# Second attention, third row tile: block transposes on VectorE and sixteen DMAs in the place of TensorE's transposes

## The chip, the cores and the metric

One core of a Trainium2 chip runs the kernel. The time is device microseconds of one execution; before the change the median of three runs is 288.34 us (288.05 to 288.49). The profile is that of one execution, taken by the hardware profiler. Its engines are TensorE (PE, and PEld for its weight loads), VectorE (DVE), ScalarE (ACT), GpSimd (POOL) and SyncE (SP, here only a queue that issues DMAs).

## The reference

One decoder layer on 512 tokens of width 1024, in float32. A projection of the input feeds two causal attentions of eight heads each. The first picks its keys by an indexer's top 128. The second is a latent attention: queries and keys of width 96 and values of width 64 come from low-rank projections. Both are gated by silu of a part of the projection, joined, projected to 1024 columns, added to a scaled residual and normalised.

What the change touches, cut to its core:

```
s = (einsum('bthd,bshd->bhts', qn, k_nope) + einsum('bthr,bsr->bhts', qp, k_pe)) * scale
s = where(causal, s, -inf)
p = softmax(s, axis=-1)
o = einsum('bhts,bshd->bthd', p, v)
...
out = concatenate([o_a, o_b], axis=-1) @ w_out
x = layernorm(alpha * x + out)
```

## The kernel before, in words

The 512 tokens make four row tiles of 128. Both attentions take them in the order 3, 2, 1, 0 (`ORDER`, L82), so that the keys of a tile, which are causal, go from 512 down to 128. A **unit** `u` is one row tile and one head; there are 32 of the first attention, then 32 of the second (`unit`, L95). Units 32 to 39 are row tile 3 of the second attention, 40 to 47 row tile 2, 48 to 55 row tile 1 (the third in order, 256 keys), 56 to 63 row tile 0 (128 keys).

Each engine has its own program, and each runs through steps `u` written out by hand. Per unit of the second attention:

- TensorE makes the scores (L1425 to L1429) at step `u`. It may run two units ahead of the mask.
- VectorE scales and masks them into `probs` and takes the row's maximum (`mask_unit`, L1062). `probs` has four places, used in turn; a place comes free with the transposes of its unit.
- ScalarE takes the exponential with the row's sum (`exp_unit`, L812).
- Two steps later VectorE takes the reciprocal of the sum and multiplies the probabilities by it (`normalise_b`, L1104, lines L1109 and L1111).
- Three steps later (`T_LAG`) TensorE turns the unit by one transpose for each 128 keys (`transposes`, L1462, line L1467) into one of two PSUM banks, and ScalarE copies it to SBUF (`copy_probsT`, L830, line L834). The turned units of the last two row tiles lie in `short_b`, those of the first two in `probsT_b`.
- TensorE multiplies the turned probabilities with the values (`outputs`, L1470, line L1507), for all heads of a row tile at once; those of the last two row tiles (units 48 to 63) come together, five steps after the last unit. Each product is two instructions.

Between these, TensorE works off the output projection in small pieces (`out_products`, L1522, line L1546). After the products of units 48 to 63 only output products are left on it. VectorE gates each tile's result (`gate_obT`, L1114, line L1120), adds the residual (L1131) and does the LayerNorm of finished tiles (L1137 to L1158) at fixed steps.

SyncE's queue, at its end (L519 to L530), loads the residual rows of the first two tiles and then, for each row tile in order, waits for the two halves of its result, stores them (L526), and reloads the residual's place for the tile after the next (L529):

```
for i, m in enumerate(ORDER):

    for b, cols in enumerate(PIECES[i][0:2]):
        sp.wait_ge(y_ready, 2 * i + b + 1)
        sp.dma_start(out[m * P:(m + 1) * P, cols], y_of(i)[:, cols]).then_inc(stored, 16)
    if i + 2 < TT:
```

Other DMAs of this queue that matter here move data from 32 partitions of SBUF to 32 others: `turn` (L461, 256 KB each, four for queries and four for keys) and `place` (L486, four of 16 KB for the rotary key, four of 128 KB, in runs of 128 bytes, for the rotary queries). In front of `place` VectorE turns blocks of 32x32 (`qpe_blocks`, L1060, and L996).

Of the kernel before, what the change touches and what calls it, by code (L numbers as in the profile page):

```python
# [6 lines left out]
P = 128  # L7
# [19 lines left out]
def build(nc, x, xT, positions, pos_row, freqs, w_in, q_norm_g, w_uq, kv_norm_g, w_ukv, w_out, ln_g, ln_b, out):  # L27
# [52 lines left out]


    ORDER = [3, 2, 1, 0]  # L82
    HEADS = A_HEADS
    NU_A = TT * HEADS
    NU = 2 * NU_A
# [28 lines left out]
    def last_user(u):  # L114
        a, b = place_of(u)
        return max([w for w in range(u) if place_of(w)[0] < b and a < place_of(w)[1]], default=None)

    def sum_col(u):

        v, m, h, N = unit(u)  # L120
        return HEADS * (A_RANK.index(v) if v < TT else v) + h

# [1 line left out]
    G_AFTER = [turned_at(TURN_AT[i])[-1] for i in range(TT)]  # L124
    slots = []
    for u in range(NU):
        slots.append(u)
        for i in range(TT):
            if u == G_AFTER[i]:
                slots.append((i,))  # L130
# [11 lines left out]
    def sb(name, kib, shape, dt=f32):  # L142
        return nc.alloc_sbuf_tensor_at(name, shape, dt, offset=base + int(kib * 1024))
# [45 lines left out]
    kb_parts = sb("kb_parts", 114, [B_QK, B_HEADS, SEQ], f32r)  # L189
    qb_parts = sb("qb_parts", 0, [B_QK, B_HEADS, SEQ], f32r)  # L190
    PARTS_OF = NPASS - 2
    relu = sb("relu", 130, [P, 4, BANK])
    vb = sb("vb", 130, [P, TT, B_HEADS * V_DIM])
    idx_tok = sb("idx_tok", 138, [P, TT, N_IDX])
# [6 lines left out]
    probsT_b = [sb(f"probsT_b{j}", kib, [P, BANK]) for j, kib in enumerate((162, 164, 166, 168, 170, 172, 174, 176, 88, 90, 196, 198))]  # L201


    short_b = [sb(f"short_b{n}", kib, [P, unit(NU - 2 * HEADS + n)[3]]) for n, kib in
               enumerate([170 + n for n in range(HEADS)] + [88 + n / 2 for n in range(HEADS)])]

    probs = sb("probs", 16, [P, NPROBS, BANK])
    trig_tmp = sb("trig_tmp", 178, [P, 2, TT * FREQ_B])
# [8 lines left out]
    pos_i = sb("pos_i", 204, [P, TT], i32)  # L217
    freq_sb = sb("freq_sb", 204.25, [P, 2 + FREQ_B])
    kpe_blk = sb("kpe_blk", 204.5, [P, TT, ROPE_D])
    SQ = 32  # L220

    def wo_lo(k, half):
        return wo_lo_a[:, (C_OUT + 2 * k + half) % RING] if k < KT // 2 else wo_lo_b[:, k - KT // 2, half]
# [21 lines left out]
    with ExitStack() as ctx:  # L245
# [42 lines left out]
        scores_ready, masked_ready, probs_ready = sem("scores_ready"), sem("masked_ready"), sem("probs_ready")  # L288
        transposed, probsT_copied, probsT_copied_dve = sem("transposed"), sem("probsT_copied"), sem("probsT_copied_dve")
        pv_done = sem("pv_done")  # L290
        qb_hi_ready, qb_low_ready = sem("qb_hi_ready"), sem("qb_low_ready")
        kb_hi_ready, kb_low_ready = sem("kb_hi_ready"), sem("kb_low_ready")
        rinv_ready, normalised = sem("rinv_ready"), sem("normalised")
# [77 lines left out]
        def wait_copied(eng, u):  # L371

            n = sum(by_dve(w) for w in range(u + 1))
            if by_dve(u):
                eng.wait_ge(probsT_copied_dve, n)
            else:
                eng.wait_ge(probsT_copied, u + 1 - n)

        def copy_free(eng, u):

            if u < NU_A:
                if last_user(u) is not None:
                    eng.wait_ge(pv_done, HEADS * (last_user(u) // HEADS + 1))
                return probsT[u][:, :]
            if u >= NU - 2 * HEADS:

                eng.wait_ge(pv_done, HEADS * (u // HEADS - 1))
            elif u >= NU_A + len(probsT_b):
                eng.wait_ge(pv_done, HEADS * ((u - len(probsT_b)) // HEADS + 1))
            return probsT_of(u)  # L390

        def probsT_of(u):

            n = u - (NU - 2 * HEADS)
            return short_b[n][:, :] if n >= 0 else probsT_b[(u - NU_A) % len(probsT_b)][:, 0:unit(u)[3]]

        def oT_src(i, b):
# [31 lines left out]
        def _(sp):  # L429
# [91 lines left out]
                sp.dma_start(x_res[:, i, :], x[m * P:(m + 1) * P, :]).then_inc(xres_loaded[i], 16)  # L521
            for i, m in enumerate(ORDER):

                for b, cols in enumerate(PIECES[i][0:2]):
                    sp.wait_ge(y_ready, 2 * i + b + 1)
                    sp.dma_start(out[m * P:(m + 1) * P, cols], y_of(i)[:, cols]).then_inc(stored, 16)  # L526
                if i + 2 < TT:
                    m2 = ORDER[i + 2]
                    sp.dma_start(x_res[:, i, :], x[m2 * P:(m2 + 1) * P, :]).then_inc(xres_loaded[i], 16)  # L529
# [159 lines left out]
        def _(act):  # L689
# [140 lines left out]
            def copy_probsT(u):  # L830
# [2 lines left out]
                dst = copy_free(act, u)  # L833
                act.activation(dst, ps_pT[:, slot_of[u] % 2, 0:N], ACT.Copy).then_inc(probsT_copied, 1)  # L834

            def copy_oT_hi(i, b):
                if i == 0 and b == 0:
                    act.wait_ge(wo_hi_ready, 2 * KT)
                if i >= 2 and b == 0:
                    act.wait_ge(out_ps_ready, 2 * (i - 1))  # L840
                if b == 0:
                    act.wait_ge(o_ps_read, TURN_RANK.index(i) + 1)
                else:
                    act.wait_ge(ob_ps_read, i + 1)
                act.activation((oT0, oT1)[i % 2][:, 0, 4 * b:4 * b + 4, :], oT_src(i, b), ACT.Copy).then_inc(oT_hi_ready, 1)
# [7 lines left out]
            for u in range(NU + T_LAG):  # L853

                if A_HALF_AT <= u < NU:
                    exp_unit(u)
                for w in turned_at(u):
                    if not by_dve(w):
                        copy_probsT(w)
                i, j = divmod(u - NU_A, HEADS)  # L860
                for t in range(1, TT - 1):
                    if u == HIGH_AT[t]:
                        copy_oT_hi(t, 0)
                if 2 <= u < A_HALF_AT:
                    exp_unit(u)
                for m in range(TT):
                    if u == VB_AT[3 * m + 2]:
                        copy_vb(m)
                if u == HIGH_AT[0]:
                    copy_oT_hi(0, 0)  # L870
                for t in range(TT):
                    if u == TURN_AT[t]:
                        turn_gate(t)
                if 0 < i < TT - 1 and j == OT_AT + 1:
                    copy_oT_hi(i - 1, 1)
                if u == NU:
                    copy_oT_hi(TT - 1, 0)
# [11 lines left out]
        def _(dve):  # L889
# [172 lines left out]
            def mask_unit(u):  # L1062
                v, m, h, N = unit(u)
                a = v < TT
                bias = spans[m - 1] if a and m > 0 else causal[:, SEQ - N:SEQ]
                scale = (A_DIM if a else B_QK) ** -0.5
                dve.wait_ge(scores_ready, u + 1)
                if u == 0:
                    dve.wait_ge(bias_ready, 1)
                if u >= NPROBS:  # L1070
                    dve.wait_ge(transposed, slot_of[u - NPROBS] + 1)
                V.tensor_tensor_reduce(out=probs[:, u % NPROBS, 0:N], in0=ps_s[:, u % 2, 0:N], in1=bias, scale=-scale,  # L1072
                                       scalar=3.0e38, op0=ALU.add, op1=ALU.min,
                                       accum_out=neg_max[:, u % 8:u % 8 + 1]).then_inc(masked_ready, 1)
# [29 lines left out]
            def normalise_b(u):  # L1104


                N, c = unit(u)[3], sum_col(u)
                dve.wait_ge(probs_ready, u + 1)
                V.reciprocal(rinv[:, u % 8:u % 8 + 1], row_sum[:, c:c + 1]).then_inc(rinv_ready, 1)  # L1109
                dve.wait_ge(rinv_ready, u - NU_A + 1)  # L1110
                V.tensor_scalar(probs[:, u % NPROBS, 0:N], probs[:, u % NPROBS, 0:N], rinv[:, u % 8:u % 8 + 1], None,  # L1111
                                ALU.mult).then_inc(normalised, 1)

            def gate_obT(i):  # L1114

# [52 lines left out]
            for u in range(NU):  # L1168
# [3 lines left out]
                    row_sums_a(1)  # L1172
                if u >= 2:
                    mask_unit(u)
                for w in turned_at(u):
                    if by_dve(w):
                        copy_probsT(w)
# [45 lines left out]
        def _(pe):  # L1223
# [238 lines left out]
            def transposes(u):  # L1462
                v, m, h, N = unit(u)
                bank = slot(slot_of[u])
                pe.wait_ge(*((probs_ready, u + 1) if u < NU_A else (normalised, u - NU_A + 1)))
                for j in range(m + 1):
                    ins = nc.tensor.transpose(bank[:, j * P:(j + 1) * P], probs[:, u % NPROBS, j * P:(j + 1) * P], ident[:, :])  # L1467
                ins.then_inc(transposed, 1)

            def outputs(u):  # L1470
# [27 lines left out]
                for w in range(u - (2 * HEADS if v == NPASS - 1 else HEADS) + 1, u, 2):  # L1498
                    v, m, h, N = unit(w)
                    i = v - TT  # L1500
                    if h == 0:
                        pe.wait_ge(*((o_ps_read, TURN_RANK.index(A_RANK[i]) + 1) if i < 2 else (ob_ps_read, i - 1)))
                    for a in range(2):
                        wait_copied(pe, w + a)
                    for j in range(m + 1):
                        for a in range(2):
                            ins = mm(ps_o[A_DIM * a:A_DIM * (a + 1), i % 2, h // 2 * P:(h // 2 + 1) * P],  # L1507
                                     vb[:, j, (h + a) * V_DIM:(h + a + 1) * V_DIM],
                                     probsT_of(w + a)[:, j * P:(j + 1) * P], start=(j == 0), stop=(j == m))
                            if j == m:  # L1510
                                ins.then_inc(pv_done, 1)

# [40 lines left out]
            for u in range(NU + PV_LAG):  # L1553
# [8 lines left out]
                if 0 <= u - OUT_AT[2] < 6:  # L1562
                    out_products(2, 4 * (u - OUT_AT[2]), 4 * (u - OUT_AT[2] + 1))
                for w in turned_at(u):
                    transposes(w)
                for n, at_u in enumerate(VB_AT):
                    if u == at_u:
                        values_b(n)
# [77 lines left out]
```

## Time and profile before

| | |
|---|---|
| median of three runs | 288.34 us (288.05 to 288.49) |
| span of the profiled execution | 285.9 us |
| time of the profiled execution itself | not listed; the runs' median is 2.4 us above the span |
| TensorE busy | 278.0 us (97% of the span) |
| VectorE busy | 233.5 us (82%) |
| GpSimd busy | 180.8 us (63%) |
| ScalarE busy | 149.0 us (52%) |
| mean granted TensorE clock | 0.992 |

The span runs from the first to the last instruction. Busy TensorE time is modelled at the ends of matmuls, which are pipelined: what one costs is read from the start of one to the start of the next. A chain of waits is followed back from the last instruction, at each step to what released it. In a timeline the columns are start, duration, engine, line, operation, operands and count; brackets hold the idle time in front and what ended it. A small q behind an engine's name means its sequencer.

### The profile page before, as it was taken

Reading aid. Unit: us, or ns where it says so; the run is one execution under the profiler, and the core shown is the slowest. Engines: PE = TensorE matmul, PEld = TensorE weight load, DVE = VectorE, ACT = ScalarE, POOL = GpSimd, SP = SyncE. Lnnn points to the kernel's source line nnn. Section 1 sums busy time; section 2 is a strip of 40 time slices with the busy share of each in tenths; the row PEclk is TensorE's granted clock in tenths of the full one; section 3 lists DMA queues with packets and bytes.
Section 4 is the critical chain, followed back from the end, with each engine's and each line's share of the span. In section 5 each row is a group of like instructions: output and inputs, shape, how many; then the busy total and the mean of one; then the engine's idle time right before and its main releaser. Section 6 shows DMA issues by size and latency. Waiting matters only on the chain.

```text
span 285.9 us, 5206 instructions
## 1 busy us (share of the span) xinstructions
PE 278.0 (97%) x1704; PEld 233.5 (82%) x1704; DVE 233.5 (82%) x536; ACT 149.0 (52%) x352; POOL 180.8 (63%) x196
## 2 busy tenths in 40 slices
PE   8999999999999999999999999999999999999990
PEld 8999987778888888888888888885778788888890
DVE  2899599899999999999984798669695968786375
ACT  4764444585433367225178696777765754542000
POOL 5798966333089999999935993875799923010012
PEclk9999999999999999999999999999999999999996
DMA  7966652222604288221228753827900000404012
GB/s 250 345 190 194 177 179 73 76 73 72 150 3 144 73 203 240 74 73 39 73 72 213 234 146 81 217 70 252 340 4 2 0 3 1 147 0 149 2 73 73
DMA packets 20090, 34.20 MB, mean 120 GB/s; under 512 B 6656, under 2 KB 9216, under 8 KB 19808
## 3 DMA queue, kind: packets, MB, share of 16 engines
q1 hardware_dynamic: 19488, 33.57, 39.8%
q10 hardware_dynamic: 576, 0.29, 0.4%
q8 instruction: 14, 0.23, 0.4%
q14 instruction: 12, 0.10, 0.1%
HBM read 26.52 MB, written 2.10 MB: 100 GB/s over the span
## 4 chain that ended last, share of the span: by engine, by line
PE 97%; DVE 1%; DVEq 0%; issue 0%; POOL 0%; POOLq 0%
PE ps L1229 52%; PE ps L1546 16%; PE ps L1467 6%; PE ps L1429 5%; PE ps L1488 3%; PE ps L1507 3%; PE ps L1411 2%; PE ps L1244 2%; PE ps L1414 2%; PE ps L1338 1%; PE ps L1364 1%; PE ps L1448 1%; PE ps L1519 1%; PE ps L1347 0%; PE ps L1321 0%; DVEq L245 0%
## 5 line engine op out<-in xcount | busy, mean ns | idle before, releaser
L566 POOL TENSOR_TENSOR w_lo<-w_raw,w_hi 128x512 fp32r<-128x512 f32 (+3 forms) x62 | 83.3, 1366 | 24.7 <-ACT w_hi L708 23.9
L708 ACT ACTIVATE w_hi<-w_raw 128x512 fp32r<-128x512 f32 (+3 forms) x62 | 35.9, 589 | 56.0 <-PE ps L1229 53.5
L815 ACT ACTIVATE probs<-probs,small 128x512 f32<-128x512 f32 (+3 forms) x64 | 35.7, 558 | 23.0 <-DVE small L1072 22.5
L1546 PE MATMUL ps<-wo_hi,oT 128*128 128x512 f32 (+1 forms) x144 | 45.5, 388 | 0.0
L1229 PE MATMUL ps<-w_hi,x_lo 128*128 128x512 f32 (+2 forms) x128 | 45.0, 357 | 0.0
L1229 PE MATMUL ps<-w_lo,x_hi 128*128 128x512 f32 (+2 forms) x128 | 44.9, 356 | 0.0
L1229 PE MATMUL ps<-x_hi,w_hi 128*128 128x512 f32 x96 | 38.1, 396 | 0.0
L1229 PE MATMUL ps<-x_hi,w_lo 128*128 128x512 f32 x96 | 37.4, 390 | 0.0
L1229 PE MATMUL ps<-x_lo,w_hi 128*128 128x512 f32 x96 | 37.4, 390 | 0.0
L1229 PE MATMUL ps<-w_hi,x_hi 128*128 128x512 f32 (+1 forms) x92 | 34.8, 378 | 0.0
L1546 PEld LDWEIGHTS ps<-wo_hi,oT 128*128 128x128 f32 x144 | 25.9, 189 | 5.1 <-issue 0.2
L1467 PE MATMUL ps<-ident,probs 128*128 128x128 f32 x160 | 28.3, 274 | 0.0
L647 POOL TENSOR_TENSOR small<-small 128x1 f32<-128x1 f32 x4 | 3.8, 949 | 36.4 <-DVE small L1142 36.4
L1467 PEld LDWEIGHTS ps<-ident,probs 128*128 128x128 f32 x160 | 19.8, 140 | 7.9 <-issue 4.2
L1229 PEld LDWEIGHTS ps<-w_hi,x_lo 128*128 128x128 f32 x128 | 24.1, 188 | 2.5
L1229 PEld LDWEIGHTS ps<-w_lo,x_hi 128*128 128x128 f32 x128 | 24.1, 188 | 2.5
L1029 DVE MATCH_REPLACE8 score<-small,score 128x256 f32<-128x256 f32 (+2 forms) x48 | 25.5, 541 | 0.0
L1026 DVE MAX8 small<-score 128x8 f32<-128x256 f32 (+2 forms) x48 | 23.5, 545 | 0.0
L1072 DVE CUSTOM_DVE_ANT_0 probs<-ps,causal 128x128 f32<-128x128 f32 (+3 forms) x40 | 17.8, 445 | 6.8 <-PE ps L1429 4.9
L1229 PEld LDWEIGHTS ps<-x_hi,w_hi 128*128 128x128 f32 x96 | 18.0, 188 | 4.9 <-ACT w_hi L708 0.7
L1229 PEld LDWEIGHTS ps<-x_lo,w_hi 128*128 128x128 f32 x96 | 18.0, 188 | 3.8
L1229 PEld LDWEIGHTS ps<-x_hi,w_lo 128*128 128x128 f32 x96 | 18.0, 188 | 3.5
(185 smaller groups left out, 622.8 us busy)
## 6 DMA issues: line engine op xcount, KB each, us to landing
w_raw<-in_w_in SPq DMA_DIRECT2D x20, 512.0 KB, 3.7
kaT_swap<-kaT SPq DMA_DIRECT2D x8, 256.0 KB, 3.8
w_raw<-in_w_out SPq DMA_DIRECT2D x4, 512.0 KB, 4.0
wo_early<-in_w_out SPq DMA_DIRECT2D x4, 512.0 KB, 4.9
wo_raw_b<-in_w_out SPq DMA_DIRECT2D x4, 512.0 KB, 5.4
x_res<-in_x SPq DMA_DIRECT2D x4, 512.0 KB, 7.0
x_raw<-in_xT SPq DMA_DIRECT2D x3, 512.0 KB, 6.4
out_y<-y SPq DMA_DIRECT2D x6, 256.0 KB, 2.0
```

Source lines behind the costliest of these rows:

```text
L566: pool.tensor_tensor(w_lo[:, s, 0:n], w_raw[:, s, 0:n], w_hi[:, s, 0:n], ALU.subtract).then_inc(w_lo_ready, 1)
L708: act.activation(dst, w_raw[:, s, 0:n], ACT.Copy).then_inc(w_hi_ready, 1)
L815: act.activation(probs[:, u % NPROBS, 0:N], probs[:, u % NPROBS, 0:N], ACT.Exp, bias=neg_max[:, u % 8:u % 8 + 1], scale=-1.0, accum_out=ro ...
L1026: step(V.max(top8[:, 8 * j:8 * j + 8], sc))
L1029: step(V.match_replace(out=sc, in_to_replace=top8[:, 8 * j:8 * j + 8], in_values=sc, imm_value=TAKEN))
L1072: V.tensor_tensor_reduce(out=probs[:, u % NPROBS, 0:N], in0=ps_s[:, u % 2, 0:N], in1=bias, scale=-scale, scalar=3.0e38, op0=ALU.add, op1=A ...
L1229: ins = mm(dst, a, b, start=start and j == 0, stop=stop and j == len(pairs) - 1)
L1429: ins = mm(ps_s[:, b, 0:N], qbT[:, h, t], kbT[:, h, 0:N], start=True, stop=True)
L1467: ins = nc.tensor.transpose(bank[:, j * P:(j + 1) * P], probs[:, u % NPROBS, j * P:(j + 1) * P], ident[:, :])
L1488: ins = mm(oa_bank(v)[A_DIM * a:A_DIM * (a + 1), h // 2 * P:(h // 2 + 1) * P], va[:, j, (h + a) * A_DIM:(h + a + 1) * A_DIM], probsT[w + 2 ...
L1507: ins = mm(ps_o[A_DIM * a:A_DIM * (a + 1), i % 2, h // 2 * P:(h // 2 + 1) * P], vb[:, j, (h + a) * V_DIM:(h + a + 1) * V_DIM], probsT_of(w ...
L1546: ins = mm(out_ps(i, b), oT[i % 2][:, o, k, :], w[:, wcols], start=first, stop=final)
```

## The change

For the eight units of the third row tile (`TURNED`, units 48 to 55) the transposes on TensorE and ScalarE's copies fall away. VectorE takes only the reciprocal. ScalarE multiplies the probabilities by it, in place, two steps after the exponential (`scale_b`). A step later VectorE transposes each unit's 128x256 in blocks of 32x32 into `turn_st` (`turn_blocks`), grouped by which quarter of the 128 keys a block belongs to. When all eight units are there, SyncE issues 16 DMAs that carry block (a, c) from partitions 32a of `turn_st` to partitions 32c of `turn_pT`, 64 KB each, 2 KB to a partition. They stand in its queue after the reload that follows the stores of row tile 3, and before the stores of row tile 2. TensorE waits for all 16 before the first value product of the row tile, and reads its moving operand from `turn_pT` as four runs of 32. `turn_st` and `turn_pT` lie where `probsT_b` 4 to 7 and 0 to 3 lie; VectorE and SyncE wait for the value products that read these. `short_b` holds only the last row tile.

```
+    SQ = 32
+    TURNED = 2 * TT - 2
+    def by_blocks(u):
+        return unit(u)[0] == TURNED
...
     for u in range(NU):
-        slots.append(u)
+        if not by_blocks(u):
+            slots.append(u)
...
+    NB = (ORDER[TURNED % TT] + 1) * P // SQ // 4
+    turn_st = sb("turn_st", 170, [P, 4, HEADS, NB, SQ])
+    turn_pT = sb("turn_pT", 162, [P, 4, HEADS, NB, SQ])
...
             for i, m in enumerate(ORDER):
+                if i == 1:
+                    sp.wait_ge(blocks_turned, HEADS)
+                    sp.wait_ge(pv_done, NU_A + 2 * HEADS)
+                    for c in range(4):
+                        for a in range(4):
+                            sp.dma_start(turn_pT[SQ * c:SQ * (c + 1), a], turn_st[SQ * a:SQ * (a + 1), c]).then_inc(blocks_placed, 16)
...
+            def scale_b(u):
+                N, n = unit(u)[3], u % HEADS
+                act.wait_ge(sums_b_ready, n + 1)
+                act.activation(probs[:, u % NPROBS, 0:N], probs[:, u % NPROBS, 0:N], ACT.Copy,
+                               scale=rinv[:, n:n + 1]).then_inc(scaled_b, 1)
...
                 if A_HALF_AT <= u < NU:
                     exp_unit(u)
+                if by_blocks(u - NORM_LAG):
+                    scale_b(u - NORM_LAG)
                 for w in turned_at(u):
-                    if not by_dve(w):
+                    if not by_dve(w) and not by_blocks(w):
                         copy_probsT(w)
...
-                if u >= NPROBS:
+                if by_blocks(u - NPROBS):
+                    dve.wait_ge(blocks_turned, (u - NPROBS) % HEADS + 1)
+                elif u >= NPROBS:
                     dve.wait_ge(transposed, slot_of[u - NPROBS] + 1)
...
                 dve.wait_ge(probs_ready, u + 1)
+                if by_blocks(u):
+                    V.reciprocal(rinv[:, u % 8:u % 8 + 1], row_sum[:, c:c + 1]).then_inc(sums_b_ready, 1)
+                    return
...
+            def turn_blocks(u):
+                N, h = unit(u)[3], u % HEADS
+                dve.wait_ge(scaled_b, h + 1)
+                if h == 0:
+                    dve.wait_ge(pv_done, NU_A + HEADS)
+                V.transpose(turn_st[:, :, h].rearrange("p c j t -> p j c t"),
+                            probs[:, u % NPROBS, 0:N].rearrange("p (j c t) -> p j c t", c=4, t=SQ)).then_inc(blocks_turned, 1)
...
                 if u >= 2:
                     mask_unit(u)
+                if by_blocks(u - T_LAG):
+                    turn_blocks(u - T_LAG)
...
-                    for a in range(2):
-                        wait_copied(pe, w + a)
+                    if v == TURNED:
+                        if h == 0:
+                            pe.wait_ge(blocks_placed, 16 * 16)
+                    else:
+                        for a in range(2):
+                            wait_copied(pe, w + a)
                     for j in range(m + 1):
                         for a in range(2):
+                            pT = turn_pT[:, :, h + a, j] if v == TURNED else probsT_of(w + a)[:, j * P:(j + 1) * P]
...
                 for w in turned_at(u):
-                    transposes(w)
+                    if not by_blocks(w):
+                        transposes(w)
```

## Rows read from the trace of the kernel before

**Rows 1.** The page's chain that ended last, share of the span by engine.

```profile
PE 97%; DVE 1%; DVEq 0%; issue 0%; POOL 0%; POOLq 0%
```

**Rows 2.** Busy time by stretch: stretch, its length, PE, PEld, DVE, ACT, POOL.

```profile
236.50:247.40 10.90, 10.90 (x63) 9.24 (x62) 10.07 (x35) 5.91 (x19) 2.36 (x2) 1.00 0.13 48
247.40:257.30 9.90, 9.90 (x54) 8.12 (x53) 7.72 (x33) 4.93 (x18) 1.01 (x1) 1.00 0.18 54
```

**Rows 3.** Timeline of TensorE: a unit's transposes, the last value products.

```profile
247.20 0.38 PE L1467 MATMUL ps<-ident,probs 128*128 128x128 f32 x2
247.41 0.39 PE L1429 MATMUL ps<-kbT,qbT 96*128 96x128 f32 x2
...
259.20 2.84 PE L1507 MATMUL ps<-short_b,vb 128*64 128x128 f32 x48
```

**Rows 4.** The chain in order of time, near the end: start, length, engine, line.

```profile
262.04 16.93 PE ps L1546 x96
279.00 0.43 DVE y_last L1131
```

**Rows 5.** Timeline of VectorE around the last unit of the third row tile.

```profile
244.43 0.15 DVE L1109 RECIPROCAL small<-small 128x1 f32<-128x1 f32 x1
244.62 0.35 DVE L1111 TENSOR_SCALAR probs<-probs,small 128x256 f32<-128x256 f32 x1
244.89 0.28 DVE L1072 CUSTOM_DVE_ANT_0 probs<-ps,causal 128x128 f32<-128x128 f32 x1
245.10 0.08 DVE L1072 DVE_READ_ACCUMULATOR2_ANT small<- 128x1 f32 x1
...
246.15 0.28 DVE L1072 CUSTOM_DVE_ANT_0 probs<-ps,causal 128x128 f32<-128x128 f32 x1
```

**Rows 6.** The tile qpe_blk: block transposes, ns min/median/max, first and last start.

```profile
L1060 DVE STREAM_TRANSPOSE qpe_blk<-qpe_tok x4: 404/405/441, 174.1 to 175.2; 128x256 f32<-128x256 f32 x4
```

**Rows 7.** Timeline of ScalarE: exponential, copy of a turned unit, scaling by a column.

```profile
245.21 0.40 ACT L815 ACTIVATE probs<-probs,small 128x128 f32<-128x128 f32 x1 [0.83 <-DVE small L1072]
...
245.81 0.38 ACT L834 ACTIVATE short_b<-ps 128x256 f32<-128x256 f32 x1
...
281.26 0.51 ACT L883 ACTIVATE y_last<-y_last,small 128x256 f32<-128x256 f32 x1 [17.79 <-POOL small L647]
```

**Rows 8.** Timeline of SyncE's queue: start, time over all issues of the row.

```profile
71.33 3.12 SPq L461 DMA_DIRECT2D qT_turned<-qT  x4
...
155.07 3.03 SPq L486 DMA_DIRECT2D kbT<-kpe_blk  x4
...
175.95 4.18 SPq L486 DMA_DIRECT2D qbT<-qpe_blk  x4
...
194.05 1.75 SPq L516 DMA_DIRECT2D wo_raw_b<-in_w_out  x4
...
246.25 0.43 SPq L529 DMA_DIRECT2D x_res<-in_x  x1
258.90 0.99 SPq L526 DMA_DIRECT2D out_y<-y  x2
```

**Rows 9.** SyncE's issues by line: count, ns min/median/max, first and last start.

```profile
L461 SPq DMA_DIRECT2D qT_turned<-qT x4: 582/613/1188, 71.3 to 73.3; - x4
...
L486 SPq DMA_DIRECT2D kbT<-kpe_blk x4: 601/655/988, 155.1 to 157.5; - x4
L486 SPq DMA_DIRECT2D qbT<-qpe_blk x4: 585/628/1817, 176.0 to 179.5; - x4
```

**Rows 10.** DMA issues of two stretches: count, KB each, median us to landing.

```profile
out_y<-y SPq DMA_DIRECT2D x2, 256.0 KB, 2.2
...
kbT<-kpe_blk SPq DMA_DIRECT2D x4, 16.0 KB, 3.3
```

**Rows 11.** Busy time by stretch after TensorE's last product; granted clock third from last.

```profile
279.00:281.00 2.00, 0.00 (x0) 0.00 (x0) 1.90 (x6) 0.00 (x0) 0.56 (x1) 1.00 0.00 0
281.00:283.00 2.00, 0.00 (x0) 0.00 (x0) 1.96 (x4) 0.51 (x1) 0.89 (x2) 0.58 0.00 0
```

More of the change, by code:

```diff
@@ L201, in build @@
     probsT_b = [sb(f"probsT_b{j}", kib, [P, BANK]) for j, kib in enumerate((162, 164, 166, 168, 170, 172, 174, 176, 88, 90, 196, 198))]
-    short_b = [sb(f"short_b{n}", kib, [P, unit(NU - 2 * HEADS + n)[3]]) for n, kib in
-               enumerate([170 + n for n in range(HEADS)] + [88 + n / 2 for n in range(HEADS)])]
+    short_b = [sb(f"short_b{n}", 88 + n / 2, [P, unit(NU - HEADS + n)[3]]) for n in range(HEADS)]
     probs = sb("probs", 16, [P, NPROBS, BANK])
@@ L219, in build @@
     kpe_blk = sb("kpe_blk", 204.5, [P, TT, ROPE_D])
-    SQ = 32
     def wo_lo(k, half):
@@ L290, in build @@
         pv_done = sem("pv_done")
+        sums_b_ready, scaled_b, blocks_turned, blocks_placed = (sem("sums_b_ready"), sem("scaled_b"), sem("blocks_turned"),
+                                                                sem("blocks_placed"))
         qb_hi_ready, qb_low_ready = sem("qb_hi_ready"), sem("qb_low_ready")
@@ L376, in wait_copied @@
             else:
-                eng.wait_ge(probsT_copied, u + 1 - n)
+                eng.wait_ge(probsT_copied, u + 1 - n - sum(by_blocks(w) for w in range(u + 1)))
         def copy_free(eng, u):
@@ L384, in copy_free @@
                 return probsT[u][:, :]
-            if u >= NU - 2 * HEADS:
-                eng.wait_ge(pv_done, HEADS * (u // HEADS - 1))
+            if u >= NU - HEADS:
+                eng.wait_ge(pv_done, NU_A + 2 * HEADS)
             elif u >= NU_A + len(probsT_b):
@@ L392, in probsT_of @@
         def probsT_of(u):
-            n = u - (NU - 2 * HEADS)
+            n = u - (NU - HEADS)
             return short_b[n][:, :] if n >= 0 else probsT_b[(u - NU_A) % len(probsT_b)][:, 0:unit(u)[3]]
@@ L1108, in normalise_b @@
                 dve.wait_ge(probs_ready, u + 1)
+                if by_blocks(u):
+                    V.reciprocal(rinv[:, u % 8:u % 8 + 1], row_sum[:, c:c + 1]).then_inc(sums_b_ready, 1)
+                    return
                 V.reciprocal(rinv[:, u % 8:u % 8 + 1], row_sum[:, c:c + 1]).then_inc(rinv_ready, 1)
-                dve.wait_ge(rinv_ready, u - NU_A + 1)
+                dve.wait_ge(rinv_ready, u - NU_A + 1 - (HEADS if u >= (TURNED + 1) * HEADS else 0))
                 V.tensor_scalar(probs[:, u % NPROBS, 0:N], probs[:, u % NPROBS, 0:N], rinv[:, u % 8:u % 8 + 1], None,
                                 ALU.mult).then_inc(normalised, 1)
+            def turn_blocks(u):
[5 more added lines that the diff above has]
+                            probs[:, u % NPROBS, 0:N].rearrange("p (j c t) -> p j c t", c=4, t=SQ)).then_inc(blocks_turned, 1)
             def gate_obT(i):
@@ L1464, in transposes @@
                 bank = slot(slot_of[u])
-                pe.wait_ge(*((probs_ready, u + 1) if u < NU_A else (normalised, u - NU_A + 1)))
+                pe.wait_ge(*((probs_ready, u + 1) if u < NU_A else
+                             (normalised, u - NU_A + 1 - (HEADS if u >= (TURNED + 1) * HEADS else 0))))
                 for j in range(m + 1):
@@ L1502, in outputs @@
                         pe.wait_ge(*((o_ps_read, TURN_RANK.index(A_RANK[i]) + 1) if i < 2 else (ob_ps_read, i - 1)))
-                    for a in range(2):
-                        wait_copied(pe, w + a)
+                    if v == TURNED:
[4 more added lines that the diff above has]
+                            wait_copied(pe, w + a)
                     for j in range(m + 1):
                         for a in range(2):
+                            pT = turn_pT[:, :, h + a, j] if v == TURNED else probsT_of(w + a)[:, j * P:(j + 1) * P]
                             ins = mm(ps_o[A_DIM * a:A_DIM * (a + 1), i % 2, h // 2 * P:(h // 2 + 1) * P],
-                                     vb[:, j, (h + a) * V_DIM:(h + a + 1) * V_DIM],
-                                     probsT_of(w + a)[:, j * P:(j + 1) * P], start=(j == 0), stop=(j == m))
+                                     vb[:, j, (h + a) * V_DIM:(h + a + 1) * V_DIM], pT, start=(j == 0), stop=(j == m))
                             if j == m:
```

## The prediction

> **What bounds the kernel now.** I read the chain that ended last first: TensorE holds 97% of it [rows 1]. That share is an average over stages, so I looked at the two stretches that hold the third row tile of the second attention. In 236.50 to 247.40 us and 247.40 to 257.30 us TensorE is busy for the whole stretch at granted clock 1.00, while VectorE has 0.83 and 2.18 us to spare (10.90 less 10.07, 9.90 less 7.72), ScalarE five each [rows 2]. So an instruction taken from TensorE here should come off the end, as long as VectorE keeps up and TensorE isn't made to wait later. From 262.04 us, behind the last value products, the chain is nothing but TensorE until VectorE takes the last residual at 279.00 [rows 4]. What delays the value products that start at 259.20 [rows 3] delays the end by as much. That start is the point that I follow.
>
> **The change part by part.** The sum is made against the profiled execution: its span is 285.9 us, the median of the three runs 288.34, and no time of its own is listed for it; the 2.4 us between are taken as constant. A measurement of this kernel can tell about 0.2% (0.58 us) from no change.
>
> *TensorE loses 16 transposes* (8 units of two). A pair holds the stream from 247.20 to 247.41 [rows 3]: 0.21 us a unit, 1.7 us in all. Nothing else goes from its stream, so it would come to the value products at 259.20 - 1.7 = 257.5. If nothing waited, the time would be 288.34 - 1.7 = 286.6.
>
> *VectorE* loses the scaling. Around the last such unit the reciprocal starts at 244.43, the scaling at 244.62, the next mask at 244.89: 0.46 us, of which the reciprocal's 0.15 stays, so 0.31 goes [rows 5]. It gains a block transpose of 128x256, 0.40 us in the trace, four of them starting within 1.1 us, so 0.36 each [rows 6]. A wash: 0.05 us a unit, at most 0.3 us over the five between the last stall and the place that matters. The cover is that slack of 0.83 us. Its new wait for ScalarE has the residual and LayerNorm work of row tile 3 queued behind it. The mask of four units later now waits for the block transpose in place of TensorE's; it was issued a step earlier on the same engine, so that ends on time.
>
> *ScalarE* loses a copy of 128x256 (0.38 us), gains a scaling of the same size. The only scaling by a column on it takes 0.51 us, the lower bound is the copy's 0.38: 0 to 0.13 us a unit, I take the upper [rows 7]. Five idle microseconds a stretch cover eight of these [rows 2]; without them the block transposes would be late by up to 8 x 0.13 = 1.0 us.
>
> *SyncE gains two waits and 16 DMAs*, 64 KB each, from 32 partitions of SBUF to 32 others. They come between the reload of x_res and the stores of row tile 2. When may the first go? Before it stand two stores and that reload, whose issue starts at 246.25 and takes 0.43 us [rows 8]: 246.7. The last block transpose stands behind the mask that starts at 246.15; in this mask's form the next instruction starts 0.21 us later (244.89 to 245.10) [rows 5], so with 0.40 behind that it is 246.8, less a little for the earlier TensorE: 246.7 too. ScalarE's scaling for it stands behind an exponential that starts at 245.21; with 0.40 and 0.51 us that gives 246.1, in time [rows 7]. I take 246.7.
>
> Then the pitch. Sixteen issues on one queue are a sum, whatever the engines behind them do. Four loads of 512 KB from HBM went out in 1.75 us, 0.44 each. Three batches of four of this very form (32 partitions to 32, SBUF to SBUF) took 3.03, 3.12 and 4.18 us, so 0.76, 0.78 and 1.05 each [rows 8]. Their shortest issues are 0.58 to 0.60 us, but each batch has one of 0.99 to 1.82 [rows 9]. So the price lies between 0.44 (another kind of source) and 1.05 (1,024 pieces to a DMA); a batch of this form without its long issue would be about 0.63. I take 0.76, that of the batch with the smallest transfers, being nearest to 64 KB.
>
> The fifteenth pitch ends at 246.7 + 15 x 0.76 = 258.1, where the last issue starts. To landing, 256 KB stores of this stretch took 2.2 us, the 16 KB moves 3.3 in a fuller queue [rows 10]; I take 2.2. All sixteen have landed at 260.3.
>
> TensorE needs them at 257.5, for the value products of this row tile stand first, those of the last row tile behind them, then all remaining output products. It waits 2.8 us, and starts 260.3 - 259.2 = 1.1 us later than before. The 1.7 us saved are eaten, and 1.1 more. Queued behind SyncE's issues are the stores of row tile 2, which go at 258.90 before [rows 8], and a reload for the last row tile, whose last residual starts at 279.00 [rows 4]: the sixteen are out by 258.9, so they cost nothing.
>
> The Trainium skill, page "DMA: Bandwidth & Descriptors", section "Issuing engines are not separate DMA queues", says that the time a sequencer takes to start a DMA is usually small beside the DMA itself. By that rule the sixteen would go out nearly together, land well before 257.5, and the sum would be 286.6. The rows above disagree: 0.6 us and more to issue, against 2.2 to land.
>
> *The value products* read their moving operand in four runs of 32 elements, 2 KB apart. No row has such an operand. Between nothing and a doubling: the 32 products of this tile of the 48 that take 2.84 us [rows 3] would add 1.9 us. I take nothing, since their number and columns stay.
>
> **The rivals.**
> - *Hidden.* The queue's long issues come from the bulk in flight around those batches. With small transfers the pitch falls to 0.63: 246.7 + 9.5 + 2.2 = 258.4, 0.8 us sooner than before: 287.5. At 0.44 the last issue starts at 253.3, the data lie there before 257.5, and the time is 286.6. For it: the shortest issues. Against: in all three batches a long one occurs, and here a 512 KB reload is just ahead. It turns to faster once the pitch is under 0.65. This is the case on the other side.
> - *Break-even.* A pitch between 0.65 and 0.72 puts the landing within 0.6 us of 259.2: 288.3. The saving on TensorE is then a wait of the same length; the change moves the transposes but doesn't shorten anything.
> - *The clock falls.* After its last product at 278.97 [rows 4] TensorE's granted clock is 1.00 to 281.00 and 0.58 on average over the next two microseconds [rows 11]: 16% of them at its full level (2.4 GHz), the rest at half (1.2 GHz). So it fell some 2.3 us after the work ended, the engine idle in between. A wait of 2.8 us could bring this about in mid-kernel. If the first 48 products then run at half speed, 2.84 us more at the most; with half of it as a lower bound the time is 289.4 + 1.4 to 2.8 = 290.8 to 292.2. The Trainium skill's page "TensorE: Matmul & The Clock Gate", section "HAM oscillation — how this bites in real kernels", tells of this for waits on DMA data. The trace before has no such wait in mid-kernel to confirm it.
> - *The strided operand* at double price: 289.4 + 1.9 = 291.3. No row speaks for it.
>
> **How the numbers follow.** Forecast (pitch 0.72 to 1.05): 0.40, 289.4 us. Hidden: 0.26, 286.6 to 287.7. Break-even: 0.21. Clock: 0.10. Strided operand: 0.03. Faster by over 0.2% is the hidden case, 0.26; within it the break-even case, 0.21; slower the other three, 0.53. Low end 287.1: between the stall-free pitch and all hidden, where a third of that case is cut. High end 291.9: it takes in most of the clock case and a pitch of up to about 0.9; a pitch of 1.05 (landing 264.7, 293.8 us) stays out. The likeliest case alone, slower, runs from 288.9 to 291.5.
>
> **What would show it.** In the profile after: no transposes of TensorE's between 231 and 249 us for this row tile; the stretch from there to the value products 1.7 us shorter; SyncE's queue with 16 issues in one row from about 246.7, and their total over 16 the pitch; TensorE idle before the value products, released by a DMA; granted clock still 1.00 behind it. If TensorE isn't idle there, the pitch was under 0.6 and the forecast is wrong. If it is idle and the first issue comes after 247.5, VectorE or ScalarE was late and my term for the start was wrong, not the pitch. If the 48 products take over 3.2 us, it is the operand or the clock, which the granted clock tells apart.

## The result and the profile after

| | before | after |
|---|---|---|
| median of six runs each | 288.19 us (287.77 to 288.68) | 286.28 us (286.06 to 286.88) |
| ratio of the medians, 95% interval | | 0.9935 (0.9921 to 0.9948) |
| span of the profiled execution | 285.9 us | 284.5 us |
| its own time | not listed | 286.27 us |
| mean granted TensorE clock | 0.992 | 0.994 |

The kernel is faster by 1.9 us (1.5 to 2.3 by the interval) where I had forecast 1.1 slower. The time lies outside the range, below its low end.

The two traces are not quite in step. The last product of the input projection starts at 152.45 before and at 152.55 after (one row each, in this order), 0.10 later, long before the change:

```profile
152.45 0.39 PE L1229 MATMUL ps<-x_lo,w_hi 128*128 128x512 f32 x1
152.55 0.39 PE L1268 MATMUL ps<-x_lo,w_hi 128*128 128x512 f32 x1
```

In the traces below, of kernels that are alike up to there, it starts between these times and 153.55. "Like for like" means that this start-up offset against the changed kernel or the one before is taken off.

First what TensorE does. Page of the changed kernel, the busy times and the chain that ended last:

```profile
PE 276.5 (97%) x1688; PEld 232.0 (82%) x1688; DVE 232.6 (82%) x536; ACT 149.2 (52%) x352; POOL 180.6 (63%) x196
...
PE 97%; DVE 1%; DVEq 0%; issue 0%; POOL 0%; POOLq 0%
```

The share is that of [rows 1], with 1.5 us less of busy TensorE time (278.0 to 276.5). The chain in order of time, near the end (start, length, engine, what and line, count):

```profile
257.76 2.84 PE ps L1552 x48
260.60 16.89 PE ps L1590 x96
```

These answer to the value products of [rows 3] and the output products of [rows 4]: the 48 products take 2.84 us as before, and the end moves with their start, 259.20 to 257.76. That is 1.44 us sooner, 1.54 like for like. The timeline of TensorE (columns as in [rows 3]), where a unit of the third row tile used to be transposed, and ahead of the value products:

```profile
246.51 1.08 PE L1590 MATMUL ps<-wo_hi,oT 128*128 128x512 f32 x4
247.43 0.27 PE L1507 MATMUL ps<-ident,probs 128*128 128x128 f32 x1
...
256.55 1.17 PE L1590 MATMUL ps<-wo_hi,oT 128*128 128x512 f32 x4
257.76 1.97 PE L1552 MATMUL ps<-turn_pT,vb 128*64 128x128 f32 x32
259.53 1.07 PE L1552 MATMUL ps<-short_b,vb 128*64 128x128 f32 x16
```

The pairs of transposes are gone; the single one left belongs to the last row tile. No bracket with idle time stands at 257.76. The 32 products with the strided operand start within 259.53 - 257.76 = 1.77 us, 55 ns each, and the 48 together take the 2.84 us of before.

SyncE's queue, by its timeline (columns as in [rows 8]) and by the tile `turn_pT` (as [rows 9], with the landing times):

```profile
243.96 1.60 SPq L542 DMA_DIRECT2D out_y<-y  x2
245.60 0.44 SPq L545 DMA_DIRECT2D x_res<-in_x  x1
246.18 10.06 SPq L539 DMA_DIRECT2D turn_pT<-turn_st  x16
257.34 1.00 SPq L542 DMA_DIRECT2D out_y<-y  x2
```

```profile
L539 SPq DMA_DIRECT2D turn_pT<-turn_st x16: 562/590/592, 246.2 to 255.6; - x16
...
DMA to landing us min/median/max: 2.0/2.0/3.2
```

All sixteen issues take 0.56 to 0.59 us and none is long, unlike each of the three batches of [rows 9]. The pitch is (255.65 - 246.18)/15 = 0.63. The last one, begun at 255.65, has landed 1.97 later, at 257.62: 0.14 us ahead of the value products. The stores behind the sixteen go out at 257.34 instead of 258.90.

VectorE and ScalarE around the last two units (timelines, columns as in [rows 5, 7]) and the block transposes by tile:

```profile
243.85 0.15 DVE L1136 RECIPROCAL small<-small 128x1 f32<-128x1 f32 x1
243.93 0.27 DVE L1098 CUSTOM_DVE_ANT_0 probs<-ps,causal 128x128 f32<-128x128 f32 x1
...
244.12 0.44 DVE L1148 STREAM_TRANSPOSE turn_st<-probs 128x256 f32<-128x256 f32 x1
244.49 0.71 DVE L1195 SCALAR_TENSOR_TENSOR y<-y,small,lnb 128x512 f32<-128x512 f32 x1
...
244.64 0.49 ACT L855 ACTIVATE probs<-probs,small 128x256 f32<-128x256 f32 x1
...
L1148 DVE STREAM_TRANSPOSE turn_st<-probs x8: 439/441/443, 231.6 to 245.7; 128x256 f32<-128x256 f32 x8
```

The reciprocal holds VectorE 0.08 us to the next start (243.85 to 243.93), where reciprocal and scaling held it 0.46 [rows 5]; the block transpose holds it 0.37 (244.12 to 244.49). A wash. ScalarE's scaling takes 0.49 us. By stretch (columns as in [rows 2]) both still have room and TensorE has none:

```profile
231.90:246.10 14.20, 14.20 (x109) 12.13 (x108) 12.22 (x43) 8.01 (x25) 2.29 (x2) 1.00 0.06 21
246.10:257.50 11.40, 11.40 (x59) 9.05 (x58) 9.97 (x37) 5.22 (x21) 1.01 (x1) 1.00 0.56 160
```

VectorE is idle 1.98 and 1.43 us in them, ScalarE over 6 in each; the granted clock is 1.00 in both.

### The profile page after: what moved, and what is told of

Read it like the earlier page. It is cut to its first block, busy times and chain, and to the rows that moved or that the text cites. A ratio compares the mean times of both kernels' runs of the same rounds, so it can differ in the third digit from the quotient of the medians.

```text
span 284.5 us, 5173 instructions
## 1 busy us (share of the span) xinstructions
PE 276.5 (97%) x1688; PEld 232.0 (82%) x1688; DVE 232.6 (82%) x536; ACT 149.2 (52%) x352; POOL 180.6 (63%) x196
## 4 chain that ended last, share of the span: by engine, by line
PE 97%; DVE 1%; DVEq 0%; issue 0%; POOL 0%; POOLq 0%
PE ps L1268 53%; PE ps L1590 16%; PE ps L1507 6%; PE ps L1468 5%; PE ps L1528 3%; PE ps L1552 3%; PE ps L1450 2%; PE ps L1453 2%; PE ps L1283 2%; PE ps L1377 1%; PE ps L1403 1%; PE ps L1487 1%; PE ps L1563 1%; PE ps L1386 0%; PE ps L1360 0%; DVEq L253 0%
## 5 line engine op out<-in xcount | busy, mean ns | idle before, releaser
L1507 PE MATMUL ps<-ident,probs 128*128 128x128 f32 x144 | 25.2, 275 | 0.0
L1507 PEld LDWEIGHTS ps<-ident,probs 128*128 128x128 f32 x144 | 17.5, 140 | 6.9 <-issue 4.2
```

## Experiments

The theory behind all of them: the gain is the sixteen transposes taken from TensorE, and it is kept only because sixteen issues in a row end just before the data are needed. The rivals: that the queue and its pitch don't matter here, or that the gain comes from elsewhere (VectorE, ScalarE). Before ran beside them with medians of 288.50 us (first four) and 288.32 us (last three).

**Twice the issues for the same bytes.**

```
-sp.dma_start(turn_pT[SQ * c:SQ * (c + 1), a], turn_st[SQ * a:SQ * (a + 1), c]).then_inc(blocks_placed, 16)
+for h in (slice(0, 4), slice(4, 8)):
+    sp.dma_start(turn_pT[SQ * c:SQ * (c + 1), a, h], turn_st[SQ * a:SQ * (a + 1), c, h]).then_inc(blocks_placed, 16)
...
-pe.wait_ge(blocks_placed, 16 * 16)
+pe.wait_ge(blocks_placed, 16 * 32)
```

> The changed kernel with each of the 16 DMAs cut in two by heads: 32 issues of 32 KB, the same bytes. Theory (issues are a flat sum of 0.633 us each, and the landing of the last is what the value products wait for): first issue at 246.2, last at 246.2 + 31 x 0.633 = 265.8, landed at 267.8, value products 10.1 us later than the 257.76 of the changed kernel, so 286.3 + 10.1 = 296.4 us; with the granted clock falling in the wait 1.4 to 2.8 us more. Rival of the forecast (every batch of four has a long issue, 0.76 on average): landed at 271.8, 300 us. Rival (the transfers, not their issues, set the landing): bytes unchanged, time unchanged at 286.3.

Measured: 298.62 us (one run). The tile `turn_pT` and TensorE's timeline of this kernel:

```profile
L540 SPq DMA_DIRECT2D turn_pT<-turn_st x32: 562/591/598, 246.7 to 266.3; - x32
...
L1553 PE MATMUL ps<-turn_pT,vb x32: 421/421/476, 268.2 to 271.5; 128*64 128x128 f32 x32
...
268.23 3.68 PE L1553 MATMUL ps<-turn_pT,vb 128*64 128x128 f32 x32 [10.04 <-DMA turn_pT<-turn_st]
271.67 1.24 PE L1553 MATMUL ps<-short_b,vb 128*64 128x128 f32 x16
```

A 32 KB issue costs what a 64 KB issue costs, so the bytes don't set the price here. TensorE stands for 10.04 us and starts 10.04 later, like for like (268.23 - 257.76 less 0.43). The rest of the loss is the clock, as the busy times by stretch show (granted clock third from last):

```profile
258.30:261.00 2.70, 0.00 (x0) 0.00 (x0) 0.14 (x1) 0.00 (x0) 0.00 (x0) 1.00 0.19 49
261.00:264.00 3.00, 0.00 (x0) 0.00 (x0) 0.00 (x0) 0.00 (x0) 0.00 (x0) 0.63 0.21 55
264.00:268.00 4.00, 0.00 (x0) 0.00 (x0) 0.00 (x0) 0.00 (x0) 0.00 (x0) 0.50 0.20 52
268.20:271.70 3.50, 3.47 (x33) 3.50 (x35) 0.00 (x0) 0.00 (x0) 0.00 (x0) 0.50 0.79 274
271.70:273.00 1.30, 1.30 (x20) 1.13 (x17) 0.72 (x2) 0.32 (x1) 0.00 (x0) 0.87 0.05 19
```

TensorE works up to 258.2 (268.23 less 10.04). The clock is full for the first stretch of the wait, falls in the second to half (1.2 of 2.4 GHz) and stays there for the rest and for most of the 48 products: a product takes 421 ns in the trace instead of 273, and the 48 take some 4.7 us instead of 2.84, 1.9 more. 286.28 + 10.0 + 1.9 + 0.4 of start-up = 298.6.

**Four issues more.** Only the DMAs to the last quarter of the keys are cut, for 20 in all.

```
-sp.dma_start(turn_pT[SQ * c:SQ * (c + 1), a], turn_st[SQ * a:SQ * (a + 1), c]).then_inc(blocks_placed, 16)
+for h in ((slice(0, 4), slice(4, 8)) if c == 3 else (slice(0, 8),)):
+    sp.dma_start(turn_pT[SQ * c:SQ * (c + 1), a, h], turn_st[SQ * a:SQ * (a + 1), c, h]).then_inc(blocks_placed, 16)
...
-pe.wait_ge(blocks_placed, 16 * 16)
+pe.wait_ge(blocks_placed, 16 * 20)
```

> The changed kernel with four of the 16 DMAs cut in two by heads: 20 issues. Theory (flat 0.633 us an issue, no slack left): landed at 246.2 + 19 x 0.633 + 2.0 = 260.2, TensorE waits 2.6 us, value products 2.5 us later: 288.8 us, slower than the kernel before the change by 0.2%. Forecast's price (0.76): landed at 262.6, 291 us. If more than a microsecond of slack were left: under 287.8 us.

Measured: 289.70 us (289.43 to 290.97 in five runs), 1.0059 (1.0036 to 1.0082) of before. The queue's issues, and the value products in TensorE's timeline:

```profile
L540 SPq DMA_DIRECT2D turn_pT<-turn_st x20: 562/591/593, 247.2 to 259.2; - x20
...
261.17 1.09 PE L1553 MATMUL ps<-turn_pT,vb 128*64 128x128 f32 x16 [2.43 <-DMA turn_pT<-turn_st]
```

The wait is four pitches, less the slack: 4 x 0.63 = 2.5, and 2.43 seen. The start comes 3.41 us after that of the changed kernel, of which 1.00 is start-up (152.55 to 153.55), so 2.41. This kernel is slower than before, as I had forecast of the change itself, with the same gain on TensorE: its value products start 0.87 us later than before, like for like (261.17 - 259.20, less 1.10). The medians of the runs lie further apart, 1.2 us, and above the 288.8 that I expected; in the traced execution the late start-up accounts for that. In the wait, and behind it, its clock holds:

```profile
259.00:262.00 3.00, 0.83 (x16) 0.87 (x18) 0.00 (x0) 0.00 (x0) 0.00 (x0) 1.00 0.49 170
```

That is one execution. Two of the other four, which were not traced, had a mean granted clock of 0.986 and 0.989, where the traced one had 0.993, and took 0.8 and 1.3 us more. Whether the clock fell in their wait isn't shown.

**The same bytes in four issues.** Each DMA moves a whole quarter to other partitions, so that the blocks come to lie in other places than the products want.

```
-for a in range(4):
-    sp.dma_start(turn_pT[SQ * c:SQ * (c + 1), a], turn_st[SQ * a:SQ * (a + 1), c]).then_inc(blocks_placed, 16)
+sp.dma_start(turn_pT[SQ * c:SQ * (c + 1)], turn_st[SQ * (3 - c):SQ * (4 - c)]).then_inc(blocks_placed, 16)
...
-pe.wait_ge(blocks_placed, 16 * 16)
+pe.wait_ge(blocks_placed, 16 * 4)
```

> The changed kernel with the same 1 MB moved by four DMAs of 256 KB, 8 KB to a partition; the blocks land in wrong places, so the output isn't the reference's. Theory (long issues come with big transfers in flight): three issues of about 0.6 us, then one over 0.9; landed by 254, no wait on TensorE, and as the 16 landed only 0.1 us late the time falls by 0.1 us at most: 286.2 us. Rival (the fourth issue of any batch is long, or the reload ahead makes it so): excluded already by the 16 flat ones. Rival (size does not matter): four issues of 0.59 us. Rival (the wait for the DMAs still costs much in the changed kernel): well under 285.8 us.

Measured: 286.58 us (286.41 to 286.79 in four runs), 0.9939 (0.9922 to 0.9956) of before. By the tile, and the value products in TensorE's timeline:

```profile
L538 SPq DMA_DIRECT2D turn_pT<-turn_st x4: 562/726/1747, 246.5 to 248.6; - x4
...
DMA to landing us min/median/max: 4.8/5.6/6.2
...
257.97 1.97 PE L1551 MATMUL ps<-turn_pT,vb 128*64 128x128 f32 x32
```

The data are there by 254.8 (248.6 and 6.2), some three microseconds early, and the value products start at 257.97, only 0.07 sooner, like for like (152.83 against 152.55). So in the changed kernel the landing is off the path but for 0.1 us or less, and a faster queue would bring nothing more. With 256 KB to a DMA the long issue is back: 0.56, 0.59, 0.86, 1.75 us.

**The transposes put back on TensorE.** The kernel is the changed one, but TensorE also makes sixteen transposes of the identity at the old places. Nobody reads them.

```
-if not by_blocks(u):
-    slots.append(u)
+slots.append(u)
...
-else:
+elif not by_blocks(slots[n - 2]):
     wait_copied(pe, slots[n - 2])
...
-if not by_blocks(w):
+if by_blocks(w):
+    bank = slot(slot_of[w])
+    for j in range(unit(w)[1] + 1):
+        ins = nc.tensor.transpose(bank[:, j * P:(j + 1) * P], ident[:, :], ident[:, :])
+    ins.then_inc(transposed, 1)
+else:
```

> The changed kernel with 16 transposes put back on TensorE in the same places, of the identity tile in place of the probabilities, their results read by nobody. Theory (the whole gain is TensorE's 16 transposes, 0.107 us each): 286.3 + 1.5 to 1.7, less the 0.1 us of waiting for the DMAs, so 287.7 to 288.0 us, level with the kernel before. Rival (the gain is in VectorE's and ScalarE's changed steps, or in waits between engines that fell away): it stays near 286.3 us.

Measured: 288.14 us (287.63 to 288.75 in ten runs), 0.9992 (0.9979 to 1.0006) of before: no difference that can be told. TensorE's timeline at one unit and ahead of the value products:

```profile
247.36 0.38 PE L1611 MATMUL ps<-ident 128*128 128x128 f32 x2
247.58 0.39 PE L1467 MATMUL ps<-kbT,qbT 96*128 96x128 f32 x2
...
258.26 1.17 PE L1589 MATMUL ps<-wo_hi,oT 128*128 128x512 f32 x4
259.37 1.97 PE L1551 MATMUL ps<-turn_pT,vb 128*64 128x128 f32 x32
```

A pair holds the stream 0.22 us; the value products come 1.61 us after those of the changed kernel, 1.56 like for like, and within 0.02 us of where they start before (259.37 - 259.20, less 0.15 of start-up). So the gain of the change is these transposes, as far as trace and runs can tell: VectorE's, ScalarE's and SyncE's new work is all in this kernel. It also gives the wait left in the changed one. From the start of the last four output products to the value products there are 1.11 us here, where the last data landed 1.0 us before, and 257.76 - 256.55 = 1.21 there: 0.10 us.

**Four issues fewer.** GpSimd copies the four blocks that stay on their partitions, and SyncE moves the other twelve.

```
 for a in range(4):
-    sp.dma_start(turn_pT[SQ * c:SQ * (c + 1), a], turn_st[SQ * a:SQ * (a + 1), c]).then_inc(blocks_placed, 16)
+    if a != c:
+        sp.dma_start(turn_pT[SQ * c:SQ * (c + 1), a], turn_st[SQ * a:SQ * (a + 1), c]).then_inc(blocks_placed, 16)
...
+pool.tensor_copy(turn_pT[SQ * c:SQ * (c + 1), c], turn_st[SQ * c:SQ * (c + 1), c]).then_inc(diag_placed, 1)
...
-pe.wait_ge(blocks_placed, 16 * 16)
+pe.wait_ge(blocks_placed, 16 * 12)
+pe.wait_ge(diag_placed, 4)
```

> The changed kernel with the four blocks that stay on their partitions copied by GpSimd (idle there from 242 to 254 us) and 12 DMAs in place of 16. Theory: first issue at 246.2, last at 246.2 + 11 x 0.633 = 253.1, landed at 255.1, 2.4 us before TensorE comes; TensorE loses its 0.1 us of waiting and no more: 0.1 us under the changed kernel's 286.3. If the landing still held the end in the changed kernel by more than the profile shows: more than 0.3 us under it. If GpSimd's copies disturb VectorE or come late: above it.

Measured: 286.82 us (286.31 to 287.21 in six runs), 0.9950 (0.9936 to 0.9965) of before. The tile, and the value products in TensorE's timeline:

```profile
L541 SPq DMA_DIRECT2D turn_pT<-turn_st x12: 562/591/598, 246.3 to 253.3; - x12
L705 POOL COPY turn_pT<-turn_st x4: 607/612/978, 246.3 to 248.7; 32x512 f32<-32x512 f32 x4
...
257.78 1.97 PE L1561 MATMUL ps<-turn_pT,vb 128*64 128x128 f32 x32
```

The data are complete at 255.24 and TensorE starts at 257.78, 0.07 sooner like for like. It buys slack of 2.5 us and no time.

**The changed kernel once more**, beside the last one:

> The changed kernel itself, beside the 12-issue one on the same chip: 286.3 us, ratio to the kernel before 0.9935 as before, inside 0.992 to 0.995.

Measured: 286.93 us (286.29 to 287.18 in five runs), 0.9950 (0.9936 to 0.9965) of before, a gain of 1.4 us here, at the edge of the ratios that I expected. So its gain was 1.9 and 1.4 us in two comparisons, the traces in step give 1.5, and the version with twelve DMAs is the same.

**Small DMAs behind large ones.** What makes an issue long? Three DMAs of 256 KB, then four of 64 KB (the blocks again lie in other places).

```
-for c in range(4):
-    for a in range(4):
-        sp.dma_start(turn_pT[SQ * c:SQ * (c + 1), a], turn_st[SQ * a:SQ * (a + 1), c]).then_inc(blocks_placed, 16)
+for c in range(3):
+    sp.dma_start(turn_pT[SQ * c:SQ * (c + 1)], turn_st[SQ * (3 - c):SQ * (4 - c)]).then_inc(blocks_placed, 16)
+for a in range(4):
+    sp.dma_start(turn_pT[SQ * 3:SQ * 4, a], turn_st[SQ * a:SQ * (a + 1), 3]).then_inc(blocks_placed, 16)
...
-pe.wait_ge(blocks_placed, 16 * 16)
+pe.wait_ge(blocks_placed, 16 * 7)
```

> The changed kernel with the same bytes in three DMAs of 256 KB and behind them four of 64 KB; blocks in wrong places, so the output isn't the reference's. Theory (an issue becomes long when the transfers ahead of it still hold the engines, whatever its own size): of the four small ones the first at least is long, 1.0 us or more, the last again 0.59. Rival (long issues belong to the big DMA itself, by its 8 KB pieces): the small four take 0.59 us each. The time is the changed kernel's less 0.1 us in both cases, 286.2.

Measured: 286.51 us (one run). SyncE's issues by line, those of 256 KB (L538) and of 64 KB (L540):

```profile
L540 SPq DMA_DIRECT2D turn_pT<-turn_st x4: 590/818/2083, 248.6 to 252.5; - x4
L538 SPq DMA_DIRECT2D turn_pT<-turn_st x3: 562/590/841, 246.5 to 247.7; - x3
```

The four small ones take 2.08, 1.05, 0.59 and 0.59 us, in this order. The very DMA that takes 0.59 among its own kind takes up to 2.08 right behind 768 KB that are still in flight, and is back to 0.59 three microseconds later. This is one execution.

## Why the prediction was wrong

**The failed step** is the pitch: "I take 0.76, that of the batch with the smallest transfers, being nearest to 64 KB." It measured 0.63. I chose the row by the size of the transfers, but the 0.76 contained one issue of 0.99 us that I now put down to what was ahead in the queue. The timeline of the kernel before shows what that was:

```profile
152.21 2.75 SPq L481 DMA_DIRECT2D kaT_swap<-kaT  x4
155.07 3.03 SPq L486 DMA_DIRECT2D kbT<-kpe_blk  x4
```

Those four kaT_swap DMAs are 256 KB each, issued until 0.1 us before the 16 KB moves. That such bulk lengthens the issues behind it is shown by the last experiment; that it did so in this batch too is inferred from it. The batch isn't a fixed price in any case: the same four DMAs, behind the same work, took between 3.00 and 4.40 us in the nine traces of this case. The longest is that of the changed kernel's repeat:

```profile
155.63 4.40 SPq L496 DMA_DIRECT2D kbT<-kpe_blk  x4
```

The sixteen took 0.63 each in that trace too (10.07 us in all). The stall-free 0.63 stood in my text and was given to the rival. Ahead of the sixteen there was one reload of 512 KB and two stores; they lengthened none.

In numbers, the landing was forecast at 260.3 and came at 257.62. Of the 2.7 us, 15 x (0.76 - 0.63) = 1.9 are the pitch; 0.5 the first issue (246.7 forecast, 246.18 seen, since VectorE runs ahead of before); 0.2 the landing time (2.2 forecast, 1.97 seen). The pitch alone would have left the landing at 258.4, 0.8 us sooner than the start before, so it alone turns the sign. All three together put it where the rest of the sum needs it: the *hidden* rival, at its far end of 286.6, though that end had been given to a pitch of 0.44 and was reached at 0.63 by the earlier start and landing. For the same reason the sign "if TensorE isn't idle there, the pitch was under 0.6" was too strict.

- *TensorE loses 1.7 us:* right. 1.54 us come off the start of the value products, and 0.10 of wait remains, so 1.6 was saved; putting the transposes back costs 1.56.
- *VectorE a wash, ScalarE covered:* right. 0.08 and 0.37 us in place of 0.46; the scaling took 0.49 where I took 0.51.
- *SyncE's first issue at 246.7:* 0.5 us late in the forecast, as above. I had taken VectorE's work at the old place "less a little".
- *Everything behind the value products moves with them:* right, 16.89 us of output products behind 2.84 us of value products.
- *The strided operand for nothing:* right, 55 ns each.
- *The sum against 288.34 us:* the changed kernel's runs lie 1.8 us above their spans, not the 2.4 that I carried over; the trace before was of an execution some 0.6 us quicker than the median, if the same 1.8 held for it. Small, and of no effect on the sign.
- *What a wait would cost:* right where it occurs. Four more issues give a wait of 2.43 us and a kernel slower than before.
- *The clock rival:* its size was right, and its condition, a wait of 2.8 us, didn't come about in the changed kernel. With 20 issues, in the traced wait of 2.43 us, the clock did not fall; in the wait of 10 us it did, some 3.6 us after TensorE's last product (258.2 to 261.8, full for 26% of the stretch from 261.00) where I had read 2.3 at the end of the kernel, and cost 1.9, within my 1.4 to 2.8. So how long a wait has to be for it isn't shown. The Trainium skill's page "TensorE: Matmul & The Clock Gate", section "HAM oscillation — how this bites in real kernels", tells of the clock falling in waits on DMA data; the trace with the long wait (granted clock 0.50 from 264.00 to 268.00) agrees with it.

The time came out as the Trainium skill's page "DMA: Bandwidth & Descriptors", section "Issuing engines are not separate DMA queues", would have it (286.6), but not for its reason. The issues were not small beside the DMAs: 0.59 us each against 2.0 from issue to landing, and 10.06 us in all. They were hidden because 11.4 us of other TensorE work stood in front of the value products, and four issues more were enough to show.

What stays open: whether the bulk ahead is what lengthened the issue in the batch that I took the 0.76 from; and what in the queue a transfer in flight uses up (its bytes, or its number of pieces), since the 256 KB DMAs differ from the others in both. Neither was tried.

## What to carry to other kernels

Price a run of small DMAs on one queue as count times pitch, and take the pitch from issues that have no large transfer in flight ahead of them; a batch's total mixes that with the queue's long issues, so look at each issue and at what went out just before. Work moved from the bound engine to DMAs paid in full here because the last landing preceded the need, by 0.14 us: put the two times side by side, and treat a slack under one or two pitches as a coin toss, since the same edit with 20 issues instead of 16 loses what it gained.

## What the hardware showed that I had not expected

- On SyncE's queue a DMA from 32 partitions of SBUF to 32 others took 0.59 us to issue at 32 KB and at 64 KB alike, 32 times in a row without one long issue.
- The same DMA at 64 KB took 2.08 us to issue right behind three of 256 KB, and the next one 1.05 (one execution).
- A moving operand in four runs of 32 elements, 2 KB apart, cost TensorE nothing: 55 ns a product, and 2.84 us for the 48 as before.
- Behind the 10 us wait the clock came back only when most of the 48 products were done: 0.50 to 271.7 us, 0.87 on average in the 1.3 us that followed, then full.
